# Sliding-window maxima before the selected maxima in the attention of a decoder step

## The diff under test

The maxima of a half come in another order: window heads first, then the turn of the compressed probabilities, then the selected heads. The compressed probabilities are computed behind the second window maximum, the blocks are chosen behind the second selected maximum, and the block maxima are masked and reduced behind the last selected one. The instructions and their shapes are the same.

```diff
         def maxima(m):
-            return [("cmp", m)] + [(SELECTED, m, r) for r in range(R)] + [("turn", m)] + \
-                [(WINDOW, m, r) for r in range(R)] + [("rows", m)]
+            return [("cmp", m)] + [(WINDOW, m, r) for r in range(R)] + [("turn", m)] + \
+                [(SELECTED, m, r) for r in range(R)] + [("rows", m)]
...
                 elif kind in (WINDOW, SELECTED):
                     maximum(item)
-                    if kind == SELECTED and item[2] == 1:
+                    if kind == WINDOW and item[2] == 1:
                         cmp_probs(m)
-                    elif kind == WINDOW and item[2] == 1:
+                    elif kind == SELECTED and item[2] == 1:
                         select(m)
+                    elif kind == SELECTED and item[2] == R - 1:
                         chosen_maximum(m)
```

## What the kernel has to compute

```python
def block(args):
    qi, gt, i = args                                   # 128 queries of a tile
    t = qpos0 + i * qb + jnp.arange(qb)
    s_c = jnp.einsum('bqgrd,bngd->bqgrn', qi, kc) * scale
    p_c = _masked_softmax(s_c, m_c, (-1,))             # 32 compressed keys
    o_c = jnp.einsum('bqgrn,bngd->bqgrd', p_c, vc)
    imp = jnp.sum(p_c, axis=3)...reshape(B, qb, KVH, ns, 2).sum(-1)
    score = jnp.where(valid, imp + jnp.where(forced, FORCE_BONUS, 0.0), -FORCE_BONUS)
    _, idx = lax.top_k(score, n_top)                   # 8 blocks for a query and a group
    ...
    p_s = _masked_softmax(s_s, m_s, (-2, -1))          # keys of the chosen blocks
    ...
    p_w = _masked_softmax(s_w, m_w, (-1,))             # the last 512 keys
    o_w = jnp.einsum('bqgrk,bkgd->bqgrd', p_w, v_w)
    return gt[..., 0:1] * o_c + gt[..., 1:2] * o_s + gt[..., 2:3] * o_w
```

## Where the time went without the edit

| | |
|---|---|
| time, median of 3 runs | 2914.34 us (2912.43 to 2914.51) |
| profiled execution: its own time, and its span | 2912.06 us, 2910.4 us |
| TensorE busy | 2673.6 us (92%) |
| VectorE busy | 1430.5 us (49%) |
| ScalarE busy | 518.6 us (18%) |
| GpSimd busy | 740.0 us (25%) |
| prompt attention, 405 to 770 us: TensorE, VectorE, ScalarE busy | 315.72, 210.15, 124.54 us |

### Its profile

How to read it: one execution, slowest core, us unless ns; L and a number is a source line. 1 busy time by engine, 2 the same in 40 slices (tenths; PEclk the granted TensorE clock), 3 DMA queues, 4 the chain that set the end, 5 groups by cost and what they waited for, 6 DMA issues and landing times. The chain is left out here.

```text
span 2910.4 us, 38161 instructions
## 1 busy us (share of the span) xinstructions
PE 2673.6 (92%) x15237; PEld 2466.0 (85%) x15237; DVE 1430.5 (49%) x2150; ACT 518.6 (18%) x738; POOL 740.0 (25%) x447
## 2 busy tenths in 40 slices
PE   8996767899898999999999989798999999999995
PEld 8995434566697999999999979798999999999983
DVE  5998655666337433333333357545633333333334
ACT  3023532333304100000000021222200000000003
POOL 4444220000022322222222213221322222222210
PEclk9998968999999999999999999899999999999998
DMA  4118700000210111111111110110111111111101
GB/s 160 60 36 212 251 1 1 1 1 1 98 44 28 43 42 42 42 42 43 43 43 43 43 36 30 44 37 29 37 44 43 43 43 43 43 43 43 43 7 62
DMA packets 75267, 144.97 MB, mean 50 GB/s; under 512 B 26478, under 2 KB 44142, under 8 KB 75118
## 3 DMA queue, kind: packets, MB, share of 16 engines
q1 hardware_dynamic: 55230, 124.96, 12.9%
q10 hardware_dynamic: 16880, 11.54, 1.3%
q0 software_dynamic: 3072, 7.35, 0.9%
HBM read 134.88 MB, written 13.07 MB: 51 GB/s over the span
## 5 line engine op out<-in xcount | busy, mean ns | idle before, releaser
L635 PE MATMUL PS<-XH,WH 128*128 128x364 f32 x3048 | 681.8, 332 | 49.0 <-DVEq L2046 13.1
L577 POOL CAST WH<-RAW 128x1024 fp32r<-128x1024 f32 x177 | 207.4, 1172 | 1952.1 <-PE PS L635 1311.9
L635 PE MATMUL PS<-XL,WH 128*128 128x364 f32 x3048 | 677.8, 331 | 0.0
L635 PE MATMUL PS<-XH,WL 128*128 128x364 f32 x3048 | 677.3, 331 | 0.0
L635 PEld LDWEIGHTS PS<-XH,WH 128*128 128x128 f32 x3048 | 535.5, 190 | 51.8 <-issue 25.4
L635 PEld LDWEIGHTS PS<-XL,WH 128*128 128x128 f32 x3048 | 535.3, 190 | 0.0
L635 PEld LDWEIGHTS PS<-XH,WL 128*128 128x128 f32 x3048 | 534.4, 189 | 0.0
L579 POOL TENSOR_TENSOR WL<-RAW,WH 128x1024 fp32r<-128x1024 f32 x177 | 466.8, 2637 | 14.2
L616 PE MATMUL PS<-HH,WH 128*128 128x364 f32 x1056 | 354.0, 335 | 29.4 <-DVE Y L1939 15.1
L1939 DVE TENSOR_TENSOR Y<-Y,PS 128x364 f32<-128x364 f32 x480 | 254.0, 533 | 230.9 <-PE PS L621 225.9
L621 PE MATMUL PS<-HL,WH 128*128 128x364 f32 x1056 | 348.1, 330 | 0.0
(11 more groups left out here) (292 smaller groups left out, 2369.2 us busy)
## 6 DMA issues: line engine op xcount, KB each, us to landing
RAW<-wst SPq DMA_DIRECT2D x174, 512.0 KB, 3.2
XRAW<-xT SPq DMA_DIRECT2D x8, 546.0 KB, 11.0
Y<-xT SPq DMA_DIRECT2D x8, 546.0 KB, 7.0
yT<-Y ACTq DMA_DIRECT2D x3, 1456.0 KB, 9.7
KVP<-cache POOLq DMA_DIRECT2D x32, 128.0 KB, 4.3
KVP<-cache SPq DMA_DIRECT2D x32, 128.0 KB, 4.1
win_old<-win_past SPq DMA_DIRECT2D x1, 4032.0 KB, 19.1
CWK<-cw_k SPq DMA_DIRECT2D x4, 512.0 KB, 6.5
```

The lines of the kernel that those rows point to most:

```text
L577: pool.tensor_copy(WH[:, s, :], RAW[:, s, :]).then_inc(hi_done, 1)
L635: mm = pe.matmul(PS[:, 3 * bank_set + c, 0:CH], w, x[:, k, c * CH:(c + 1) * CH], start=(q == 0 and w is hi and x is XH), stop=(q == len(ks ...
```

## Expected

TensorE, in order and nearly full, waits for VectorE's last maxima before the turn into rows. Tails of 0.7, 1.1 and 1.6 us, two groups each, make 6.8, taken as 6: 2920.4 us, 8 times in 10 within 2915.5 to 2925.5.

## Timing with the edit

The kernel needs nearly the same time, 0.18% more.

The changed kernel takes 2919.63 us (median of 14 runs, 2914.58 to 2923.4), the kernel before 2914.51 us (14 runs, 2912.43 to 2916.1): a ratio of 1.0018, with a 95% interval of 1.0010 to 1.0026, so 2.9 to 7.6 us slower. That is within 0.2%, if only just.

What follows compares the result with a forecast made beforehand.

Steps and rivals of the forecast that it cites:

- some slack: Some tails ahead of the turn into rows in the last three tiles were expected to have slack: 6.8 us taken as 6.
- The delay of the turn: Last three tiles: longer VectorE tail delays the turn into rows by about 0.7, 1.1 and 1.6 us a group, 6.8 in all.
- Shorter maxima in front of the turn of the probabilities free VectorE where TensorE wasn't waiting late in the stage: Late in the prompt attention, window maxima ahead of the probabilities' turn relieve VectorE, not TensorE; no gain was counted.
- The earlier halves: Ten earlier groups, reductions of nearly equal length in both kinds: perhaps 0.1 us change each, in either direction.
- The way to the other side: Not slower, 2914 us, if earlier groups gain from window maxima without causal product and late turns hide half their tails.

## Afterwards

### Why the prediction held, and which step of it failed

The forecast was 2920.4 us (2915.5 to 2925.5), with slower by over 0.2% the likeliest (0.52, against 0.42 for a change within 0.2%); measured were 2919.63 us, 5.1 us or 0.18% more than before, just within 0.2%. The direction held. The main cause is the one that was named: in the last three tiles, with 768 to 1024 selected keys, the long selected reductions on VectorE now stand right ahead of the turn of all maxima into rows, and TensorE waits there for them. But it is worth 2.7 us and not the 6 that were forecast (6.8 worked out, less some slack); the rest of the measured 5.1 us lies elsewhere.

**The delay of the turn: right in its sum, the parts off by up to 0.2 us.** The forecast said that the long selected reductions, put ahead of the turn of the maxima into rows, would delay that turn by about 0.7, 1.1 and 1.6 us in each half of 768, 896 and 1024 keys, 6.8 us in all. TensorE turns the compressed probabilities once within each half, so the start times of that turn and of the turn into rows split a half in two: a front part, from one turn into rows to the turn of the probabilities, and a back part from there to the next turn into rows. For the kernel before and the changed one, the two halves of 768, 896 and 1024 keys, in us:

| selected keys | rows to probabilities, before and after | probabilities to rows, before and after |
|---|---|---|
| 768 | 15.15, 17.27 and 14.68, 16.80 | 7.17, 7.17 and 7.69, 7.67 |
| 896 | 15.34, 17.52 and 14.62, 16.81 | 8.16, 8.15 and 9.29, 9.29 |
| 1024 | 16.93, 19.09 and 15.99, 18.13 | 7.22, 7.22 and 9.04, 9.06 |
| sum | 101.30 and 97.03 | 45.09 and 52.04 |

The back part grew by 6.95 us: by 0.5, 1.1 and 1.8 us a half.

**The step that failed: "Shorter maxima in front of the turn of the probabilities free VectorE where TensorE wasn't waiting late in the stage".** The front part was given no gain, and it shrank by 4.27 us. What left it was TensorE's own work: the scores of the selected keys moved behind the turn of the probabilities, and the shorter ones of the window took their place. Timelines of the kernel before and of the changed one in a half of 1024 keys, a window unit and a selected unit behind the turn:

```profile
712.38 0.45 PE L938 MATMUL PS<-KK,XH 128*128 128x512 f32 x2
...
712.67 0.64 PE L968 MATMUL PS<-PT,VNAT 128*128 128x512 f32 x1
```

```profile
719.56 0.63 PE L938 MATMUL PS<-KK,XH 128*128 128x512 f32 x2
...
720.03 0.22 PE L941 MATMUL PS<-CAUSR,IDR 128*128 128x128 f32 x1
...
720.09 0.64 PE L968 MATMUL PS<-PT,VNAT 128*128 128x512 f32 x1
```

From its start to the next product a window unit holds TensorE for 0.29 us, a selected unit for 0.53, since it has more keys and a causal product. Four of them make 0.96 us, and 0.94 and 0.96 us is what the front part lost in these halves. The forecast counted the whole delay of the turn as waiting; but TensorE spent 4.27 of the 6.95 us on products that it no longer had to do in front. What is left, 6.95 less 4.27, is the 2.68 us by which the last six halves are longer. TensorE's waits right ahead of the turn into rows bear this out: 0.94, 0.96 and 0.06 us a half before, 1.11, 1.42 and 0.95 after, so 3.0 us more in the six halves and not 6.8. (Some 0.3 us between 3.0 and 2.68 were gained elsewhere in these halves, most of it in those of 768 keys.)

**Main cause, shown.** In four profiled kernels with the new order in the last six halves (the changed one, the one with the new order there alone, one with extra products on TensorE, and one with shortened maxima) the three with whole maxima took 149.07 to 149.12 us for them; the six profiled kernels with the old order and whole maxima there took 146.34 to 146.43. With the selected maxima cut to 640 keys the new order fell by 4.28 us, to 144.79, the old one by 0.93, to 145.46. So it is the length of the selected reductions at that place: 0.82 us for 640 keys and 1.22 for 1024, ahead of a turn that TensorE waits for. In the four halves whose maxima are of equal length (512 and 640 keys) the old order took 83.84 to 84.01 us in six profiles and the new one 83.97 to 84.00 in three, so no cost of the order shows; in two more with the new order one stretch was longer, at a lower granted clock.

**The earlier halves: not settled.** The forecast gave them 0.1 us each in either direction. With the new order in the first six halves alone the kernel took 2913.54 us, beside 2913.86 for the kernel before (the interval of the ratio is 0.9993 to 1.0011); in the first ten alone it took 2918.49, beside 2913.79. The way to the other side that the forecast named, 2914 us, had two parts: that these halves would gain, and that the late turns would hide half of their tails. No gain was seen. The second part came true and more: 4.27 of the 6.95 us cost nothing.

**What stays open: some 2 us.** Steady differences add to 2.9 us (2.7, and 0.24 from the first maxima to the first turn into rows), the lower end of the 2.9 to 7.6 us measured. The new order in the last six halves alone took 2919.05 us, in the first ten alone 2918.49 (2913.79 for the kernel before beside both), in the middle four alone 2916.25 (2913.86 beside it). These don't add up to the whole. An unchanged copy of the kernel before took 2913.84, a ratio of 0.9996 to it, and so doesn't show this excess. The profiles have most of it where TensorE's granted clock is below 1.00, and there single profiles can't be compared: the same copy needed 2.4 us more from the first to the sixth turn than the kernel before, and the stretch ahead of the first maxima, in which no kernel was changed, took 406.1 to 411.8 us in the profiles without extra products. Whether the new order makes the lower clock likelier was not settled: extra products on TensorE didn't hold the clock, and cost 16 us. That the sum of the forecast came out close is so partly by luck: an overrated tail made room for a part that the forecast didn't have.

The Trainium skill's page "VectorE: DVE Perf Modes" (the perf-mode tier table) lists the reduction as an operation that has only its slowest mode. The trace agrees as far as it goes: 279 ns for 128 keys and 1226 for 1024, so 1.06 ns for each further key.

### What to carry to other kernels

Where an engine executes in order and waits at one place in a loop, what counts is the work of its partner between the last product that it gives and the place where it waits; put the short reductions last. When a unit is moved across such a place, move the engine's own share of it in the sum as well: a delay counted from the partner alone is a wait only as far as the engine has nothing to do meanwhile. Cutting the lengths of the suspected operation in both orders tells place from length at once, and at the full granted clock stretches between repeated events repeat to within 0.1 us (six halves in 146.34 to 146.43 us in six profiles) where medians of whole runs differ by two.

### What the runs showed of the hardware

TensorE's granted clock between 420 and 520 us differed from execution to execution of one program (0.77 and 0.90, then 0.70 and 0.86), and 2.4 us of time went with it, nearly half of what the change did to the median. Filling the wait of 7 to 10 us ahead of that stretch with products, and part of the waits in it, gave 1.00 in the wait and 0.81 and 0.68 right behind it. The Trainium skill's page "TensorE: Matmul & The Clock Gate" (part 1, on the clock gate) has the clock follow how busy TensorE has been of late; no run here shows how busy it would have had to be to keep the full clock in this stretch.
